# Projection stage: one gate piece first and one in the middle, tap 2 by ScalarE and GpSimd for three blocks of four, squares of odd head blocks by ScalarE

## The chip, the cores and the metric

The kernel runs on all 8 cores of one Trainium2 chip. Each core has TensorE (PE in the profile; its weight loads are PEld), VectorE (DVE), ScalarE (ACT), GpSimd (POOL) and SyncE (SP), which work on queues of their own and wait for each other by semaphores. The metric is the device time of the slowest core, in microseconds. Every core computes one prompt sequence and one eighth of the samples, so all run the same program on other data.

## The reference

A decoder step of two layers over a prompt group and a sample group. Layer 0 mixes tokens by a gated delta rule, layer 1 by pooling windows; each is followed by a gated feed-forward part with a short convolution. Only the input projection of layer 0 matters here:

```python
proj = jnp.einsum('bld,de->ble', h, w_in)
qkv = proj[..., :GDN_CONV_CH]                       # 3072 channels: q, k, v
z = proj[..., GDN_CONV_CH:GDN_CONV_CH + GDN_VAL]    # 1024 gate channels
qkv_c, conv_new = causal_dwconv(conv_prev, qkv, conv_w)   # 4 taps per channel
qkv_c = jax.nn.silu(qkv_c.astype(jnp.float32))
q = l2norm(q) * (GDN_DK ** -0.5); k = l2norm(k)     # sums of squares over a head
o = o * jax.nn.silu(z...)                            # later
```

Channels lie on the 128 partitions, tokens along the row. So q, k and v are 24 blocks of 128 channels (blocks 0 to 15 are q and k, the head blocks whose squares are needed), and the gate is blocks 24 to 31.

## The kernel before, in words

The tokens of a core are cut into six tiles: 272, four times 384, and 256 with 128 sample tokens (the last). A tile goes through projection (P), delta rule in chunks, output projection, feed-forward 0, pooling mixer (M), feed-forward 1. Every engine walks the same program order, written out by hand: the stages are generators that yield after each step, and all engines' queues are built from them in the same interleaving. The projections of tiles 0 and 1 stand alone ahead of the loop. The projection of tile k+2 is interleaved with the pooling mixer of tile k, item by item (`pe_proj(pe, k + 2, k)` and its twins): at item m each engine first does its mixer step m, then its projection step.

A projection has 32 items, one for each block, in the order of `P_MIXED`, a list of weight pieces of two blocks each. Pieces 12 to 15 are the gate. The last tile uses another list, `P_GATES`. Pieces come from HBM into seven slots in the order of the list, six pieces ahead, so the list also sets the order of the DMAs.

For a block of q, k or v, TensorE puts eight matmuls into one of five PSUM banks (L930; gate blocks L921). ScalarE writes the last tap into an accumulator in SBUF (L969). VectorE adds taps 2, 1 and 0 in place (L1028), each waiting for the one before; tap 0 frees the bank. For blocks that `split` names, ScalarE writes tap 2 to a buffer beside it instead (L973, three buffers), VectorE does taps 1 and 0 only, and GpSimd adds the buffer (L891). Two items later ScalarE applies silu (L954), after tap 0 or, for split blocks, after GpSimd's sum. From item 12 on GpSimd squares the head block of twelve items before (L896), for the sums over a head that TensorE takes in the next stage. Gate blocks take one ScalarE silu (L978).

The mixer's part in these stages: VectorE's norms (L1456, items 0 to 3), GpSimd's 20 window sums (L1431, items 0 to 12), VectorE's means (L1482, at items 5, 9, 12 and 14), TensorE's group maps (L1506) and VectorE's updates of the residual (L1465, items 9 to 19), squares of the updated residual one item later (L804 on GpSimd, L812 on ScalarE), the row factor of the next norm by ScalarE at item 24 (L833, L835), and VectorE's eight norms (L841) at items 26 to 29, which the next stage's first matmuls read.

## Time and profile before

| | us |
|---|---|
| median of 3 runs | 2214.42 (2210.67 to 2217.96) |
| the profiled execution | 2220.36 |
| span of its slowest core (core 5) | 2218.8 |
| spans of its other cores | 2201.0 to 2214.9 |
| mean granted TensorE clock, cores 0 to 3 / 4 to 7 | 0.92 / 0.91 |
| busy on core 5: PE / DVE / ACT / POOL | 1855.6 / 1479.3 / 1206.5 / 922.1 |

Where the page says "idle before <- X", the engine stood still in front of instructions of this group, and X is what it waited for last. The granted clock is a share of full speed.

### The profile page before, as it was taken

What the parts mean: (1) busy time and instruction counts of PE and PEld (TensorE: products, weight loads), DVE (VectorE), ACT (ScalarE), POOL (GpSimd) and SP (SyncE); (2) the same over time, 40 slices, a digit from 0 to 9 for tenths busy, and PEclk for the clock granted to TensorE, in tenths of its full rate; (3) what the DMA queues carried; (4) which work ended last, traced back from release to release, by engine and by line L of the source; (5) the groups of instructions that cost most, each with busy time, mean ns of one, the idle gap of its engine ahead of it and who ended that gap; (6) DMA issues with size and microseconds to landing.
All of it is one profiled execution on the core that took longest, in us unless ns stands there. A gap on an engine that the chain in (4) does not pass through costs nothing.

```text
span 2218.8 us, 46662 instructions; the slowest of 8 cores (2201.0 to 2218.8 us)
## 1 busy us (share of the span) xinstructions
PE 1855.6 (84%) x14974; PEld 1231.7 (56%) x14974; DVE 1479.3 (67%) x2559; ACT 1206.5 (54%) x2397; POOL 922.1 (42%) x1135
## 2 busy tenths in 40 slices
PE   4667877777888998999898999896998969989497
PEld 2444565645655554665554565564565635468285
DVE  2454667577656777856778856759758667667484
ACT  3434657548537647746647746645754625346173
POOL 3520634345433555432455433442423354523632
PEclk9765899989998999999999999998999979989689
DMA  9991787648998766887565667753444446985254
GB/s 172 152 106 38 157 160 136 137 136 153 188 197 207 148 201 149 179 183 236 145 211 153 176 174 178 192 190 107 148 156 163 151 143 235 304 289 183 95 169 141
DMA packets 112394, 373.77 MB, mean 168 GB/s; under 512 B 12816, under 2 KB 14864, under 8 KB 111376
## 3 DMA queue, kind: packets, MB, share of 16 engines
q1 hardware_dynamic: 83968, 272.12, 37.4%
q0 software_dynamic: 28192, 98.68, 30.0%
q8 instruction: 129, 2.11, 0.4%
q14 instruction: 105, 0.86, 0.1%
HBM read 411.62 MB, written 70.90 MB: 217 GB/s over the span
## 4 chain that ended last, share of the span: by engine, by line
PE 53%; DVE 15%; issue 12%; ACT 9%; DMA 6%; POOL 4%; DVEq 0%; ACTq 0%; SPq 0%; POOLq 0%
PE pb L930 23%; PE pb L1325 12%; DVE arena L1028 6%; PE pb L1735 4%; PE pb L1567 2%; PE pb L932 2%; PE pb L921 2%; PE pb L1722 2%; DMA WS<-wts 2%; DVE U L841 2%; PE pb L823 1%; ACT arena L1824 1%; ACT arena L1238 1%; DVE arena L1902 1%; DMA w<-WS 1%
## 5 line engine op out<-in xcount | busy, mean ns | idle before, releaser
L930 PE MATMUL pb<-U,WS 128*128 128x386 bf16 (+5 forms) x5376 | 984.7, 322 | 56.7 <-DVE arena L1028 37.9
L1028 DVE SCALAR_TENSOR_TENSOR arena<-pb,vecs_sb,arena 128x384 f32<-128x384 f32 (+3 forms) x1428 | 822.0, 601 | 201.1 <-ACT arena L1238 101.8
L930 PEld LDWEIGHTS pb<-U,WS 128*128 128x128 bf16 x5376 | 521.9, 101 | 343.4 <-issue 107.2
L1238 ACT ACTIVATE arena<-pb,vecs_sb 128x384 f32<-128x384 f32 (+2 forms) x528 | 345.2, 659 | 240.8 <-PE pb L930 213.2
L1302 POOL TENSOR_TENSOR arena<-arena 128x384 bf16<-128x384 f32 (+2 forms) x264 | 241.4, 915 | 463.2 <-ACT arena L1252 403.7
L1824 ACT ACTIVATE arena<-pb 128x512 bf16<-128x512 f32 (+1 forms) x461 | 259.9, 581 | 264.7 <-PE pb L1735 175.8
L1325 PE MATMUL pb<-arena,WS 128*128 128x384 bf16 (+1 forms) x2112 | 378.6, 320 | 9.1 <-DMA WS<-w 5.2
L1325 PEld LDWEIGHTS pb<-arena,WS 128*128 128x128 bf16 x2112 | 197.2, 98 | 108.9 <-issue 12.9
L1917 DVE TENSOR_TENSOR arena<-pb,msk 128x512 bf16<-128x512 f32 (+1 forms) x238 | 156.8, 671 | 122.7 <-PE pb L1722 120.5
L717 POOL DMA_DIRECT2D WS<-wts x182 | 105.3, 580 | 269.1 <-PE pb L1325 70.9
L804 POOL TENSOR_TENSOR sqF<-xT 128x384 bf16<-128x384 f32 (+1 forms) x120 | 100.6, 840 | 260.7 <-DVE xT L1361 178.9
L812 ACT ACTIVATE sqF<-xT 128x384 bf16<-128x384 f32 (+1 forms) x120 | 60.0, 502 | 224.8 <-DVE xT L1361 113.6
L1735 PE MATMUL pb<-arena 128*128 128x128 bf16 (+1 forms) x1472 | 148.1, 230 | 37.5 <-DVE arena L1917 17.9
L932 PE MATMUL pb<-U,WS 128*128 128x128 bf16 x896 | 169.5, 235 | 0.0
L1735 PEld LDWEIGHTS pb<-arena 128*128 128x128 bf16 (+1 forms) x1472 | 107.7, 102 | 87.1 <-issue 62.1
L1361 DVE TENSOR_TENSOR xT<-pb,xT 128x384 f32<-128x384 f32 (+1 forms) x96 | 51.6, 538 | 128.6 <-PE pb L1325 127.7
L1252 ACT ACTIVATE arena<-arena 128x384 f32<-128x384 f32 (+2 forms) x264 | 132.8, 503 | 2.3 <-DVE arena L1028 1.7
L1431 POOL TENSOR_TENSOR arena<-arena 128x398 f32<-128x398 f32 (+13 forms) x140 | 109.0, 811 | 30.8 <-DVE arena L1456 19.8
L823 PE MATMUL pb<-sqF,ones_m 128*128 128x384 bf16 (+1 forms) x240 | 67.8, 345 | 47.3 <-POOL sqF L804 39.5
L1722 PE MATMUL pb<-arena 128*128 128x128 bf16 (+1 forms) x808 | 80.5, 228 | 22.4 <-ACT arena L1824 14.3
L891 POOL TENSOR_TENSOR arena<-arena 128x384 f32<-128x384 f32 (+1 forms) x60 | 57.5, 959 | 98.6 <-DVE arena L1028 96.5
L954 ACT ACTIVATE arena<-arena 128x384 bf16<-128x384 f32 (+2 forms) x144 | 69.8, 486 | 52.6 <-POOL arena L891 34.2
(178 smaller groups left out, 2253.7 us busy)
## 6 DMA issues: line engine op xcount, KB each, us to landing
WS<-w SPq DMA_DIRECT2D x264, 512.0 KB, 4.5
WS<-wts POOLq DMA_DIRECT2D x120, 512.0 KB, 8.5
WS<-w SPq DMA_DIRECT2D x130, 352.0 KB, 3.7
w<-WS SPq DMA_DIRECT2D x48, 512.0 KB, 7.1
WS<-wts POOLq DMA_DIRECT2D x62, 352.0 KB, 6.8
w<-WS SPq DMA_DIRECT2D x32, 352.0 KB, 6.0
w<-wts POOLq DMA_DIRECT2D x17, 512.0 KB, 18.8
xT<-xin SPq DMA_DIRECT2D x20, 384.0 KB, 12.3
```

Source lines behind the costliest of these rows:

```text
L930: i = pe.e.matmul(pb[:, 0:nP + H], lhsT=w, rhs=xn[:, 0:nP + H], start=(kc == 0), stop=(kc == 7), skip_group_check=st.last)
L932: i = pe.e.matmul(groups(pb, nP + H, 16, H)[:, :, H:], lhsT=w, rhs=S8(xn[:, nP + H:nP + H + 128]), start=False, stop=(kc == 7), skip_group ...
L1028: return dve.e.scalar_tensor_tensor(out=acc, in0=pb[:, tap:tap + n], scalar=w, in1=acc, op0=ALU.mult, op1=ALU.add)
L1238: act.e.activation(out=self.acc(k, sg, s), in_=pb[:, 2:2 + st.wide(2)], func=AF.Identity, bias=self.vcol(fcb, fc), scale=self.vcol(fcw, 2 ...
L1252: act.e.activation(out=self.gate(k, sg, i), in_=self.acc(k, sg, 2 * i), func=AF.Silu).then_inc(*S["silu"].mark(k, sg, i))
L1302: ins = pool.e.tensor_tensor(out=h[:, 0:st.nP], in0=sa[:, 0:st.nP], in1=acc[:, 0:st.nP], op=ALU.mult)
L1325: ins = pe.e.matmul(pb[:, 0:n], lhsT=w[:, j, :], rhs=b["hT"][:, i, 0:n], start=(i == 0), stop=(i == 21))
L1431: pool.e.tensor_tensor(out=sl(dst, lo, WW), in0=sl(src, lo, WW), in1=sl(src, lo - sh, WW - sh), op=ALU.add).then_inc(*S["win"].mark(k, g, ...
L1722: i = mm(p[0:L, sl(hh)], lhsT=v["LI"][0:L, sl(h)], rhs=idb if lev == 1 else B[0:L, sl(h)], start=True, stop=True)
L1735: i = mm(p[0:L, sl(hh)], lhsT=a[0:L, sl(h)], rhs=c[0:L, sl(h)], start=True, stop=True)
L1824: cp = lambda out, in_, sc=1.0: act.e.activation(out=out, in_=in_, func=AF.Copy, scale=sc)
L1917: tt(out=h3(out[0:L, cs], L), in0=h3(P()[0:L, 0:4 * L], L), in1=m, op=ALU.mult).then_inc(*mark(k, "A", j, "-" + name))
```

## The change

The list of pieces becomes one gate piece, eight pieces of heads (blocks 0 to 15), one gate piece, the other four of v, two gate pieces. `split` takes in blocks 1, 2 and 3 of every four, 18 of 24 in place of 12, in all tiles but the last, and the three buffers go round among them. The squares of head blocks with an odd number move from GpSimd to ScalarE, except in the last tile, with a semaphore of their own.

```diff
-P_MIXED = (12, 13) + tuple(range(12)) + (14, 15)
+P_MIXED = (12,) + tuple(range(8)) + (13,) + tuple(range(8, 12)) + (14, 15)
...
-                    pool.e.tensor_tensor(out=acc, in0=acc, in1=b["spt"][c // 2 % 3][:, 0:n], op=ALU.add).then_inc(*S["ad"].mark(k, c))
-                if 0 <= idx - SQH_SLOT < 16:
+                    pool.e.tensor_tensor(out=acc, in0=acc, in1=self.tap_2(k, c), op=ALU.add).then_inc(*S["ad"].mark(k, c))
+                if 0 <= idx - SQH_SLOT < 16 and not self.sq_by_act(k, idx - SQH_SLOT):
...
+    def sq_by_act(self, k, c):
+
+        return not TILES[k].last and c % 2 == 1
+
     def split(self, k, c):
 
-        return not TILES[k].last and c % 2 == 1
+        return not TILES[k].last and c % 4 > 0
+
+    def tap_2(self, k, c):
+
+        spt = self.b["spt"]
+        return spt[(c - c // 4 - 1) % 3][:, 0:TILES[k].NT]
...
-                        if fc >= 6:
-                            act.wait_ge(S["ad"], k, fc - 6)
-                        act.e.activation(out=b["spt"][fc // 2 % 3][:, 0:n], in_=pb[:, 2:2 + n], func=AF.Copy, scale=self.vcol("gcw", 48 + fc)).then_inc(*S["t2"].mark(k, fc))
+                        if fc >= 5:
+                            act.wait_ge(S["ad"], k, fc - 4)
+                        act.e.activation(out=self.tap_2(k, fc), in_=pb[:, 2:2 + n], func=AF.Copy, scale=self.vcol("gcw", 48 + fc)).then_inc(*S["t2"].mark(k, fc))
...
+                if 0 <= idx - SQH_SLOT < 16 and self.sq_by_act(k, idx - SQH_SLOT):
+                    c = idx - SQH_SLOT
+                    act.wait_ge(S["silu"], k, "P", c)
+                    act.e.activation(out=b["sq16"][:, c, 0:n], in_=b["QKVZ"][:, c, 0:n], func=AF.Square).then_inc(*S["sqk"].mark(k, c))
...
-            pe.wait_ge(S["sqh"], k, 15)
+            pe.wait_ge(S["sqh"], k, 15 if st.last else 14)
+            if not st.last:
+                pe.wait_ge(S["sqk"], k, 15)
```

The lines of the changed kernel up to L932 keep their numbers. Behind them silu L954 becomes L963, the last tap L969 L978, tap 2 L973 L982, the gate L978 L987, VectorE's tap L1028 L1041, the window sum L1431 L1446, and ScalarE's new square is L991.

TensorE in the projection of tile 1 (L921 gate blocks, eight matmuls each; L930 the others), before:

```order
L921 MATMUL pb<-U,WS 128x384 x32
L930 MATMUL pb<-U,WS 128x387 x192
L921 MATMUL pb<-U,WS 128x384 x32
L1038 MATMUL pb<-wba_sb,U 128x16 x24
```

and now:

```order
L921 MATMUL pb<-U,WS 128x384 x16
L930 MATMUL pb<-U,WS 128x387 x128
L921 MATMUL pb<-U,WS 128x384 x16
L930 MATMUL pb<-U,WS 128x387 x64
L921 MATMUL pb<-U,WS 128x384 x32
L1051 MATMUL pb<-wba_sb,U 128x16 x24
```

Two of the four gate blocks that stood ahead of the heads now stand after sixteen of them.

GpSimd in the mixed stage of tile 3, from the mixer's first copy to the first square of a head block, before:

```order
L1393 COPY arena<-HP 128x8x15
L1431 TENSOR_TENSOR arena<-arena 128x398 x2
L1431 TENSOR_TENSOR arena<-arena 128x396 x2
L1431 TENSOR_TENSOR arena<-arena 128x392 x2
L1431 TENSOR_TENSOR arena<-arena 128x384 x2
L1431 TENSOR_TENSOR arena<-arena 128x398 x2
L1431 TENSOR_TENSOR arena<-arena 128x396 x2
L891 TENSOR_TENSOR arena<-arena 128x384
L1431 TENSOR_TENSOR arena<-arena 128x392 x2
L1431 TENSOR_TENSOR arena<-arena 128x398
L891 TENSOR_TENSOR arena<-arena 128x384
L1431 TENSOR_TENSOR arena<-arena 128x398
```

and now, from the ninth window sum on:

```order
L1446 TENSOR_TENSOR arena<-arena 128x398
L891 TENSOR_TENSOR arena<-arena 128x384
L1446 TENSOR_TENSOR arena<-arena 128x398
L1446 TENSOR_TENSOR arena<-arena 128x396
L891 TENSOR_TENSOR arena<-arena 128x384
L1446 TENSOR_TENSOR arena<-arena 128x396
L891 TENSOR_TENSOR arena<-arena 128x384
L1446 TENSOR_TENSOR arena<-arena 128x392 x2
L1446 TENSOR_TENSOR arena<-arena 128x398
L891 TENSOR_TENSOR arena<-arena 128x384
L1446 TENSOR_TENSOR arena<-arena 128x398
```

The first eight window sums are unmoved ahead of it. Between the ninth and the sixteenth now stand four sums of blocks (L891) where two stood; up to the last window sum there are six in place of three.

ScalarE in the same stage, items 18 to 20 (L969 last tap, L973 tap 2, L954 silu, L812 square of the residual), before:

```order
L812 ACTIVATE sqF<-xT 128x384
L969 ACTIVATE arena<-pb,vecs_sb 128x384
L954 ACTIVATE arena<-arena 128x384
L969 ACTIVATE arena<-pb,vecs_sb 128x384
L973 ACTIVATE arena<-pb,vecs_sb 128x384
L954 ACTIVATE arena<-arena 128x384
L812 ACTIVATE sqF<-xT 128x384
L969 ACTIVATE arena<-pb,vecs_sb 128x384
```

and now, from the end of item 17 on:

```order
L963 ACTIVATE arena<-arena 128x384
L991 ACTIVATE arena<-arena 128x384
L812 ACTIVATE sqF<-xT 128x384
L987 ACTIVATE arena<-pb 128x384 x2
L991 ACTIVATE arena<-arena 128x384
L812 ACTIVATE sqF<-xT 128x384
L978 ACTIVATE arena<-pb,vecs_sb 128x384
L963 ACTIVATE arena<-arena 128x384
```

Between the two squares of the residual (items 18 and 20) stood the last taps, a tap 2 and silus of two blocks; now two gate silus and one square of a head block stand there.

## Rows read from the trace of the kernel before

**Rows 1.** Busy us by stage: PE, PEld, DVE, ACT, POOL, clock, DMA share, GB/s.
```profile
32.00:75.00 43.00, 37.39 (x280) 26.23 (x280) 31.48 (x69) 26.93 (x69) 26.67 (x43) 0.94 0.97 162
210.00:261.00 51.00, 48.96 (x288) 27.50 (x286) 36.47 (x63) 33.41 (x69) 27.44 (x34) 0.90 0.56 131
455.00:522.00 67.00, 52.76 (x309) 29.19 (x310) 53.55 (x107) 37.82 (x76) 43.45 (x59) 0.93 0.45 112
522.00:655.00 133.00, 106.08 (x1039) 82.89 (x1037) 80.74 (x160) 74.65 (x144) 58.68 (x84) 0.94 1.03 191
798.00:864.00 66.00, 53.44 (x327) 29.40 (x326) 56.53 (x98) 40.37 (x80) 48.72 (x60) 0.98 0.52 150
1136.00:1200.00 64.00, 54.16 (x312) 29.17 (x312) 55.11 (x93) 40.34 (x80) 47.54 (x58) 0.94 0.53 155
```
**Rows 2.** Groups of instructions, 798 to 864: busy us, mean ns, idle before and releaser.
```profile
L1028 DVE SCALAR_TENSOR_TENSOR arena<-pb,vecs_sb,arena 128x384 f32<-128x384 f32 x60 | 36.1, 614 | 8.1 <-ACT arena L969 3.6 <-ACT arena L973 0.7
L1482 DVE SCALAR_TENSOR_TENSOR U<-arena 128x384 bf16<-128x384 f32 x8 | 6.4, 846 | 0.0
...
L1431 POOL TENSOR_TENSOR arena<-arena 128x398 f32<-128x398 f32 (+3 forms) x20 | 17.0, 876 | 3.8 <-DVE arena L1456 2.7 <-DVE U L1482 1.1
L896 POOL TENSOR_TENSOR arena<-arena 128x384 bf16<-128x384 bf16 x16 | 13.6, 860 | 0.0
L891 POOL TENSOR_TENSOR arena<-arena 128x384 f32<-128x384 f32 x12 | 12.3, 1024 | 10.6 <-DVE arena L1028 10.5
...
L973 ACT ACTIVATE arena<-pb,vecs_sb 128x384 f32<-128x384 f32 x12 | 7.0, 580 | 0.0
L833 ACT ACT_TABLE_LOAD x1 | 1.3, 1283 | 0.0
```
**Rows 3.** Timeline of VectorE, tile 3's mixed stage: start, us, what, idle before.
```profile
807.80 2.06 DVE L1028 SCALAR_TENSOR_TENSOR arena<-pb,vecs_sb,arena 128x384 f32<-128x384 f32 x3 [2.10 <-ACT arena L969]
...
842.10 0.61 DVE L1465 SCALAR_TENSOR_TENSOR xT<-pb,vecs_sb,xT 128x384 f32<-128x384 f32 x1
842.62 7.80 DVE L1028 SCALAR_TENSOR_TENSOR arena<-pb,vecs_sb,arena 128x384 f32<-128x384 f32 x12
851.91 2.06 DVE L1028 SCALAR_TENSOR_TENSOR arena<-pb,vecs_sb,arena 128x384 f32<-128x384 f32 x3 [1.49 <-ACT arena L969]
854.69 1.34 DVE L1028 SCALAR_TENSOR_TENSOR arena<-pb,vecs_sb,arena 128x384 f32<-128x384 f32 x2 [0.72 <-ACT arena L973]
...
861.26 2.18 DVE L841 SCALAR_TENSOR_TENSOR U<-xT,vecs_sb,pb 128x384 bf16<-128x384 f32 x4
```
**Rows 4.** Timeline of VectorE, tile 2's mixed stage, its first taps.
```profile
463.97 1.34 DVE L1028 SCALAR_TENSOR_TENSOR arena<-pb,vecs_sb,arena 128x384 f32<-128x384 f32 x2 [5.92 <-ACT arena L969]
```
**Rows 5.** Timeline of VectorE and of TensorE, tile 1's projection.
```profile
238.66 7.04 DVE L1028 SCALAR_TENSOR_TENSOR arena<-pb,vecs_sb,arena 128x384 f32<-128x384 f32 x11
...
236.15 11.67 PE L930 MATMUL pb<-U,WS 128*128 128x387 bf16 x69
...
224.99 10.34 PE L930 MATMUL pb<-U,WS 128*128 128x387 bf16 x51
```
**Rows 6.** Timeline of ScalarE, tile 3's mixed stage, from item 20 on.
```profile
842.80 0.52 ACT L812 ACTIVATE sqF<-xT 128x384 bf16<-128x384 f32 x1 [1.35 <-DVE xT L1465]
843.23 0.56 ACT L969 ACTIVATE arena<-pb,vecs_sb 128x384 f32<-128x384 f32 x1
843.69 0.51 ACT L954 ACTIVATE arena<-arena 128x384 bf16<-128x384 f32 x1
844.11 0.57 ACT L969 ACTIVATE arena<-pb,vecs_sb 128x384 f32<-128x384 f32 x1
```
**Rows 7.** Timeline of TensorE, tile 0's projection, the last weight piece.
```profile
72.55 2.03 PE L921 MATMUL pb<-U,WS 128*128 128x272 bf16 x16 [1.21 <-DMA WS<-wts]
```
**Rows 8.** Busy us of two stretches of tile 3's stage, columns as in rows 1.
```profile
802.00:814.00 12.00, 12.00 (x69) 6.85 (x68) 9.42 (x17) 6.66 (x13) 11.27 (x14) 0.91 0.64 213
814.00:826.00 12.00, 10.38 (x61) 5.64 (x59) 11.22 (x19) 7.58 (x17) 10.64 (x13) 1.00 0.44 145
```

More of the change, by code:

```diff
@@ L91 @@
     "xh": "the right edge of a normed tile is kept",
-    "sqP": "GpSimd's squares of a block", "sqh": "the squares of head blocks", "hal": "the left edge of a normed tile", "inj": "a sample's state stands before its tokens in PSUM",
+    "sqP": "GpSimd's squares of a block", "sqh": "GpSimd's squares of head blocks", "sqk": "ScalarE's squares of head blocks", "hal": "the left edge of a normed tile", "inj": "a sample's state stands before its tokens in PSUM",
     "spl": "a step of the decay factors' split", "h": "a gated tile", "ad": "tap 2 is added to a projection tile", "tl": "a tail is kept", "win": "a step of the window sums", "cpool": "a GpSimd step of a chunk", "iniP": "constants",
```

## The prediction

> **What bounds the kernel now.** I read the busy time of each engine by stage first, since the share over the whole run (PE 84%) is a mean of stages with different limits. The change touches the projection of tiles 0 to 4 only. Tiles 0 and 1 have theirs alone, near 32 to 75 and 210 to 261 us; tiles 2, 3 and 4 have theirs interleaved with the pooling mixer of the tile two before (455 to 522, 798 to 864, 1136 to 1200). In [rows 1] the three mixed stages show VectorE busy 53.6 to 56.5 us of 64 to 67, TensorE 52.8 to 54.2, ScalarE only 38 to 40, GpSimd 43 to 49. That is no verdict yet, so the second view is the groups of the stage of tile 3 [rows 2]: 60 taps (L1028) hold VectorE for 36.1 us. The third is VectorE's timeline there [rows 3]. After the first tap at 807.80 it hardly stops: the two stops worth naming are 1.49 and 0.72 us near 850. The stage ends with VectorE's four last norms at 861.26, and TensorE's next stage needs those. So in a mixed stage VectorE ends last.
>
> Two unit prices come out of these rows. Three taps on one block take 2.06 us with a last one of 0.62, so a tap that follows a tap of its own block starts 0.72 us after it. In tile 1, eleven taps take 7.04 us [rows 5]: ten steps of 0.642, or 3.21 for two blocks (one of three taps, one of two). Three of those five steps are 0.72, so the other two are 0.53. A 3-tap block costs 1.97 us and a 2-tap block 1.25.
>
> Tile 1's own projection is different. TensorE is busy 48.96 of 51.00 us [rows 1] and has 1.33 us per block at full clock: 69 matmuls in 11.67 us are 0.167 each [rows 5]. In a stretch at 0.81 it has 1.60 (51 matmuls in 10.34 us). VectorE's 1.61 per block is just behind. Tile 0's projection runs with its DMA engines 0.97 busy, and its last weight piece arrives so that TensorE waits 1.21 us for it at 72.55 [rows 7].
>
> **The change part by part.** The sum is made per stage against the profiled execution (2220.4 us, span 2218.8), 6 us above the median of the runs shown; the difference is then taken from the median.
>
> *Tap 2 off VectorE for six more blocks a tile.* Each is a step of 0.72, so 4.3 us less on VectorE in a stage. It adds six ScalarE copies (0.580 each, L973) and six GpSimd sums (1.02 each, L891) [rows 2]. ScalarE starts the next instruction 0.42 to 0.46 us after the last one [rows 6], so six copies take 2.7 us of its queue. The added wait (the copy waits for the sum of the block four before) costs nothing: the silu of that block, which waits for the same sum, stands earlier in ScalarE's queue.
>
> *One gate piece less ahead of the heads.* The first head block is now item 2 of TensorE's order in place of item 4: 2 x 1.33 = 2.7 us earlier. VectorE has nothing to do before its first tap for 2.10 us in tile 3 [rows 3] and for 5.92 us in tile 2 [rows 4]. In tile 3 the block will be ready a little after the sixth norm, and a stop of 0.4 stays, so 1.7 us are gained; in tile 2 all 2.7.
>
> *The gate piece in the middle* (items 18 and 19). Now, at item 20, ScalarE first squares the residual block that VectorE's L1465 has just updated (842.10 to 842.71), at 842.80, and then makes the next block's first term, 843.23 to 843.79 [rows 6]. VectorE fills that time with taps of the block at item 19: twelve taps start at 842.62 [rows 3]. With gates at 18 and 19 there are no such taps, and VectorE stands from 842.71 to about 843.9. Cost 1.2 us in each mixed stage, nothing in tiles 0 and 1.
>
> *Squares of odd head blocks on ScalarE.* Eight squares leave GpSimd (0.860 each, L896, so 6.9 us; with 6.1 of new sums its total hardly moves) and join ScalarE at 0.44 each, 3.5 us. They stand between silus at items 13 to 27. In items 20 to 27 of a mixed stage ScalarE gains two copies and four squares, 2.6 us. It also does the row factor of the next norm there with two table loads, and those are the waits of 1.49 and 0.72 on L969 and L973 in [rows 3]. Lower bound 0 (ScalarE has idle time, 26 us of 66), upper bound all 2.6. I take 0.9, nearer the low end, because the waits now are 2.2 us and the queue ahead of them grows by about one square and one copy.
>
> The sum: tiles 3 and 4 each 4.3 + 1.7 - 1.2 - 0.9 = 3.9 us; tile 2 4.3 + 2.7 - 1.2 - 0.9 = 4.9. Tile 1: VectorE's mean block falls from 1.61 to 1.43 (5.72 for four), below or near TensorE's 1.33 to 1.60, so TensorE's 2.0 us of idle time [rows 1] can go but no more; 2.0. Tile 0: its pieces come at the pace of the DMA engines; 0. In all 3.9 + 3.9 + 4.9 + 2.0 = 14.7 us, so 2214.4 - 14.7 = 2199.7, or 2205.7 for the profiled execution. What follows a stage starts by its end, so I carry the sum through.
>
> Two rules were weighed against this. ScalarE squares L812 at 842.80 between copies and silus, and the next instructions start 0.43 and 0.46 us later with no table load between [rows 6]. The Trainium skill (ScalarE: Activation LUTs, "Table sets: the hidden batching unit") says that functions load as sets and that a switch to a function of another set costs a load of about 2.7 us. If squares and silus lay in different sets, that would be an estimate of 16 x 2.7 = 43 us a stage; the trace shows one set.
>
> The means of the pooling mixer (L1482) take 0.846 us on average where a tap of the same size takes 0.614 [rows 2]. The Trainium skill (SBUF — State Buffer, "SBUF: two separate sides") says that a VectorE instruction with two SBUF inputs and a GpSimd instruction that reads SBUF shut each other out for the whole instruction. The trace agrees in sign; taps read PSUM and are not slowed. With three more sums in that part the rule would add at most about 3 x 1.0 us to a mixed stage.
>
> **The rivals.**
> *GpSimd's queue holds the mixer back.* Up to item 12 it has the 20 window sums (17.0 us), and it is busy 11.27 and 10.64 us of two stretches of 12 [rows 8]. Three more sums of 1.0 stand in front of the last windows and of the silus that wait for them. By hand its lag stays inside the blocks that VectorE has in stock, but with little room. If the 2.9 us show in each mixed stage: 14.7 - 8.7 = 6.0, so 2208.4.
> *Weights decide after tile 2.* Between 522 and 655 the DMA engines are 1.03 busy [rows 1]. If weights land there by the clock and not by TensorE's progress, the gains of tiles 1 and 2 (6.9) vanish: 2206.6. Against it: each load waits for a slot that TensorE frees, so the loads shift too.
> *ScalarE takes VectorE's place* (the other side). Fourteen instructions more a tile, 6.3 us at 0.45. If its queue, stalled on GpSimd's sums, sets the pace through the stage, each mixed stage of tiles 3 and 4 is 6.3 - 1.7 = 4.6 longer, tile 2's 3.6, tile 1's 4.3: 17 us slower, 2231.5. It decides once VectorE waits for L969 and L973 some 6 us more per stage than the 4.3 now [rows 2]. Against it: ScalarE is busy 40 of 66 us.
> *A table load at each change between square and silu.* At the 1.28 us of a load [rows 2], 16 x 1.28 = 20.5 us in five stages: about 2317. [Rows 6] speak against it.
>
> **How the numbers follow.** Chances: forecast 0.60, GpSimd 0.17, weights 0.13, ScalarE 0.09, tables 0.01. Best case: no cost from the two ScalarE terms (2.1 us in each of three stages) and the last 1.2 us of tile 0, 14.7 + 6.3 + 1.2 = 22.2, so 2192. Worst case of the forecast with its neighbours: the rest of the queue (1.7) and GpSimd (2.9) in three stages, 14.7 - 13.8 = 0.9, so 2213.5. The range is 2191 to 2214. A measurement of this kernel can tell about 0.3%, 6.6 us, from no change. Faster by more: 0.56 of the forecast, half of GpSimd's, most of the weights' case, 0.72 together. Within: 0.18. Slower: 0.10.
>
> **What would show it.** Right: L1028 with 54 instructions in a mixed stage and about 32.5 us; the stop before the first tap under 0.6 us in tile 3 and near 3.3 in tile 2; a stop of about 1.2 before the first tap at item 20; mixed stages 4 to 5 us shorter; tile 1's 2 us shorter. Wrong: VectorE's waits for L969 and L973 above 8 us in a mixed stage, means that wait for window sums, a granted clock that falls in these stages, or weights that TensorE waits for behind tile 2.

## The result, and the profile after

| | before | after |
|---|---|---|
| median (us) | 2212.2 (7 runs) | 2207.46 (7 runs) |
| ratio, 95% interval | | 0.9967 (0.9955 to 0.9979) |
| the profiled execution | 2220.36 | 2204.86 |
| span of its slowest core | 2218.8 (core 5) | 2203.3 (core 4) |

By the ratio the kernel became 0.33% faster, 7.3 us (4.6 to 10.0 by the interval), which puts it at 2204.9 beside 2212.2. The forecast was 14.7 us, 2199.7. So the sign was right and the range (2191 to 2214) held the time, but half of the sum did not come, and that the range held it is owed to its width. The ratios in this document leave out executions in which one die ran at a lower clock than the other, while the median after (2207.46) still has two of them in it, so ratios are compared. The profiled execution of before (2220.36) lay above all its timed runs (2210.58 to 2217.96), and the two spans are 15.5 us apart, twice the timed difference. So no loss or gain is read from the spans.

In place of them I measured each stage in the trace, on all eight cores: from the first gate matmul of a projection to the eighth matmul of what TensorE computes behind it. For tiles 2 to 4 that is the first group that has used all eight norms of VectorE. In tile 1 the end is the first matmul with the weights of the next stage. The table has the median over the cores in us, worked out from the start times in the traces.

| | tile 1 | tile 2 | tile 3 | tile 4 | sum against before |
|---|---|---|---|---|---|
| before | 57.8 | 67.7 | 63.3 | 63.4 | |
| after | 55.2 | 65.3 | 61.9 | 61.7 | -8.1 |
| forecast | -2.0 | -4.9 | -3.9 | -3.9 | -14.7 |

The stages' sum, -8.1, fits the timed -7.3 (with the mean over the cores in place of the median it is -6.8). So the gain was not lost behind the stages; it is missing within the three mixed ones, which gave 5.5 us of the 12.7 forecast. Tile 1 gave what was forecast or a little more: 2.6 us by the median, 2.1 by the mean.

The stage of tile 3 shows where. First its groups in the changed kernel (busy us, mean ns of one, idle time before them and its releasers); L1041 is the tap, L1497 the means, L1446 the window sums, L891 GpSimd's sums of tap 2, L896 its squares of head blocks, L963 ScalarE's silus, L991 its new squares. The window takes in one tap of the next stage.

```profile
L1041 DVE SCALAR_TENSOR_TENSOR arena<-pb,vecs_sb,arena 128x384 f32<-128x384 f32 x55 | 33.2, 614 | 9.1 <-ACT arena L978 4.2 <-ACT arena L982 1.1 <-ACT arena L1253 0.5
L891 POOL TENSOR_TENSOR arena<-arena 128x384 f32<-128x384 f32 x18 | 18.5, 1029 | 10.7 <-DVE arena L1041 9.4 <-ACT arena L963 1.3
L1446 POOL TENSOR_TENSOR arena<-arena 128x398 f32<-128x398 f32 (+3 forms) x20 | 17.9, 922 | 3.0 <-DVE arena L1471 3.0
L963 ACT ACTIVATE arena<-arena 128x384 bf16<-128x384 f32 x24 | 12.6, 525 | 9.9 <-POOL arena L891 9.8
L1497 DVE SCALAR_TENSOR_TENSOR U<-arena 128x384 bf16<-128x384 f32 x8 | 7.9, 1029 | 0.0
L991 ACT ACTIVATE arena<-arena 128x384 bf16<-128x384 bf16 x8 | 4.2, 524 | 0.0
```

Against [rows 2] the taps fell from 36.1 us to 32.6 (54 of the 55), as forecast. The means rose from 6.4 to 7.9 us, 1029 ns each in place of 846, with no idle time ahead of them. GpSimd's window sums also became slower, 922 ns in place of 876. The squares (L991) have no table load beside them.

VectorE's timeline of that stage (start, us, what, idle time before it):

```profile
795.53 2.06 DVE L1041 SCALAR_TENSOR_TENSOR arena<-pb,vecs_sb,arena 128x384 f32<-128x384 f32 x3 [0.43 <-ACT arena L978]
...
801.05 1.95 DVE L1497 SCALAR_TENSOR_TENSOR U<-arena 128x384 bf16<-128x384 f32 x2
...
808.08 1.34 DVE L1041 SCALAR_TENSOR_TENSOR arena<-pb,vecs_sb,arena 128x384 f32<-128x384 f32 x2 [0.43 <-ACT arena L982]
809.33 1.98 DVE L1497 SCALAR_TENSOR_TENSOR U<-arena 128x384 bf16<-128x384 f32 x2
...
816.74 2.08 DVE L1497 SCALAR_TENSOR_TENSOR U<-arena 128x384 bf16<-128x384 f32 x2
...
821.76 1.92 DVE L1497 SCALAR_TENSOR_TENSOR U<-arena 128x384 bf16<-128x384 f32 x2
...
833.20 5.81 DVE L1041 SCALAR_TENSOR_TENSOR arena<-pb,vecs_sb,arena 128x384 f32<-128x384 f32 x9 [1.19 <-ACT arena L978]
841.63 2.06 DVE L1041 SCALAR_TENSOR_TENSOR arena<-pb,vecs_sb,arena 128x384 f32<-128x384 f32 x3 [2.62 <-ACT arena L978]
844.40 1.34 DVE L1041 SCALAR_TENSOR_TENSOR arena<-pb,vecs_sb,arena 128x384 f32<-128x384 f32 x2 [0.72 <-ACT arena L982]
...
850.25 2.18 DVE L841 SCALAR_TENSOR_TENSOR U<-xT,vecs_sb,pb 128x384 bf16<-128x384 f32 x4
```

Read against [rows 3]: the stop before the first tap is 0.43 us where it was 2.10. A stop of 1.19 us stands at item 20 where there was none. The stops near item 24 are 2.62 + 0.72 where they were 1.49 + 0.72. Two things are in no term of the sum: the four pairs of means at 1.92 to 2.08 us each, and a stop of 0.43 us at 808.08, where ScalarE's tap 2 (L982) came late. Added up: -4.3 - 1.7 + 1.2 + 1.1 + 1.5 + 0.4 = -1.8; the stage became 1.4 shorter.

GpSimd's timeline beside the last two pairs of means:

```profile
815.47 1.65 POOL L1446 TENSOR_TENSOR arena<-arena 128x398 f32<-128x398 f32 x2
817.09 1.31 POOL L891 TENSOR_TENSOR arena<-arena 128x384 f32<-128x384 f32 x1
818.36 1.14 POOL L896 TENSOR_TENSOR arena<-arena 128x384 bf16<-128x384 bf16 x1
820.22 1.00 POOL L891 TENSOR_TENSOR arena<-arena 128x384 f32<-128x384 f32 x1 [0.72 <-DVE arena L1041]
821.17 0.83 POOL L804 TENSOR_TENSOR sqF<-xT 128x384 bf16<-128x384 f32 x1
821.99 1.27 POOL L891 TENSOR_TENSOR arena<-arena 128x384 f32<-128x384 f32 x1
```

The sums that meet a means instruction take 1.31 and 1.27 us, the one at 820.22, which meets none, 1.00. Both engines are slower in that moment.

One thing more shows only when the cores are read one by one. In tiles 3 and 4 of the kernel before, no core had TensorE at half clock (1.2 GHz) ahead of the last 9 us of the stage. In the changed kernel every core has it for 3.4 us, some 21 to 25 us into the stage; the few cores of later runs that lack this stretch have stages of the same length, so it costs nothing that can be seen. But on five of the sixteen (cores 2 and 6 in tile 3, cores 3, 6 and 7 in tile 4) a second stretch of 6.8 us follows, at some 34 to 42 us, and there the stage is 0.9 to 1.2 us longer: VectorE's stop at item 20 is 1.98 to 2.16 us in place of 1.19, and the stop near item 24 2.33 in place of 2.62. Core 6 in tile 3, its stage starting at 780.34 (VectorE, then the busy time by engine with the granted clock, 0.53):

```profile
823.87 3.31 DVE L1041 SCALAR_TENSOR_TENSOR arena<-pb,vecs_sb,arena 128x384 f32<-128x384 f32 x5 [2.16 <-ACT arena L978]
...
815.00:822.00 7.00, 5.62 (x21) 2.43 (x19) 6.29 (x12) 6.06 (x14) 4.74 (x7) 0.53 0.01 4
```

The median hides this; over all cores it adds 0.3 us to tile 3 and 0.4 to tile 4. Tile 2 has its own case of it. Its stage begins at half clock, for 3 us or for nearly 6. Where it is nearly 6, the first tap comes 1.2 to 1.5 us later and the stage is about as much longer. In the changed kernel that is core 4 alone (66.6 us), in the kernel before no core.

### The profile page after: what moved, and what is told of

Read it like the earlier page. It is cut to its first block, busy times and chain, and to the rows that moved or that the text cites. A ratio compares the mean times of both kernels' runs of the same rounds, so it can differ in the third digit from the quotient of the medians.

```text
span 2203.3 us, 46727 instructions; the slowest of 8 cores (2186.3 to 2203.3 us)
## 1 busy us (share of the span) xinstructions
PE 1850.1 (84%) x14974; PEld 1228.4 (56%) x14974; DVE 1466.8 (67%) x2529; ACT 1231.7 (56%) x2467; POOL 921.4 (42%) x1125
## 3 DMA queue, kind: packets, MB, share of 16 engines
q8 instruction: 129, 2.11, 0.4%
## 4 chain that ended last, share of the span: by engine, by line
PE 56%; DVE 13%; issue 11%; ACT 10%; DMA 6%; POOL 4%; DVEq 0%; ACTq 0%; SPq 0%; POOLq 0%
PE pb L930 25%; PE pb L1340 12%; DVE arena L1041 4%; PE pb L1750 4%; PE pb L1582 3%; PE pb L932 2%; PE pb L921 2%; DMA WS<-wts 2%; PE pb L1737 2%; DVE U L841 2%; PE pb L823 1%; ACT arena L1253 1%; ACT arena L1839 1%; DVE U L1497 1%; DVE arena L1917 1%
## 5 line engine op out<-in xcount | busy, mean ns | idle before, releaser
L930 PE MATMUL pb<-U,WS 128*128 128x386 bf16 (+5 forms) x5376 | 977.1, 321 | 52.3 <-DVE arena L1041 33.5
L1041 DVE SCALAR_TENSOR_TENSOR arena<-pb,vecs_sb,arena 128x384 f32<-128x384 f32 (+3 forms) x1398 | 804.4, 601 | 197.4 <-ACT arena L1253 99.8
L930 PEld LDWEIGHTS pb<-U,WS 128*128 128x128 bf16 x5376 | 520.5, 100 | 333.9 <-issue 105.9
L812 ACT ACTIVATE sqF<-xT 128x384 bf16<-128x384 f32 (+1 forms) x120 | 60.0, 502 | 212.9 <-DVE xT L1376 113.7
L932 PE MATMUL pb<-U,WS 128*128 128x128 bf16 x896 | 164.7, 231 | 0.0
L1750 PEld LDWEIGHTS pb<-arena 128*128 128x128 bf16 (+1 forms) x1472 | 106.0, 101 | 87.8 <-issue 63.4
L891 POOL TENSOR_TENSOR arena<-arena 128x384 f32<-128x384 f32 (+1 forms) x90 | 86.5, 963 | 100.8 <-DVE arena L1041 95.8
L1446 POOL TENSOR_TENSOR arena<-arena 128x398 f32<-128x398 f32 (+13 forms) x140 | 110.9, 823 | 22.7 <-DVE arena L1471 19.7
L963 ACT ACTIVATE arena<-arena 128x384 bf16<-128x384 f32 (+2 forms) x144 | 70.6, 491 | 46.4 <-POOL arena L891 34.3
```

The costliest lines, as they stand in the source:

```text
L930: i = pe.e.matmul(pb[:, 0:nP + H], lhsT=w, rhs=xn[:, 0:nP + H], start=(kc == 0), stop=(kc == 7), skip_group_check=st.last)
L932: i = pe.e.matmul(groups(pb, nP + H, 16, H)[:, :, H:], lhsT=w, rhs=S8(xn[:, nP + H:nP + H + 128]), start=False, stop=(kc == 7), skip_group ...
L1041: return dve.e.scalar_tensor_tensor(out=acc, in0=pb[:, tap:tap + n], scalar=w, in1=acc, op0=ALU.mult, op1=ALU.add)
L1446: pool.e.tensor_tensor(out=sl(dst, lo, WW), in0=sl(src, lo, WW), in1=sl(src, lo - sh, WW - sh), op=ALU.add).then_inc(*S["win"].mark(k, g, ...
L1750: i = mm(p[0:L, sl(hh)], lhsT=a[0:L, sl(h)], rhs=c[0:L, sl(h)], start=True, stop=True)
```

## The experiments

All are timed against the kernel before on the same chip. "Stages" are the four values of the table above, tiles 1 to 4. The intervals reach 2 to 5 us to either side, so two changed kernels whose ratios are closer than that are not told apart by their times.

The expectations weigh two readings of the missing half. In the "port theory" VectorE's means and GpSimd's instructions hold each other up. In the "queue theory" ScalarE's longer queue makes VectorE wait. The first expectation measures a stage to the first matmul of the decay factors, so its lengths are 2 to 3 us shorter than in the table, in tile 1 9 us.

### The three parts, each alone

The first run has only the new list of pieces:

```diff
-P_MIXED = (12, 13) + tuple(range(12)) + (14, 15)
+P_MIXED = (12,) + tuple(range(8)) + (13,) + tuple(range(8, 12)) + (14, 15)
```

> Only the new order of weight pieces; taps, sums and squares as before. Stage lengths are from TensorE's first gate matmul to the first matmul of the decay factors (before: 65.3, 60.2, 61.2 us in tiles 2, 3, 4; 49.2 in tile 1; changed kernel: 63.1, 58.9, 59.5 and 47.0). Port theory (the missing 2 us a stage went to VectorE's means, which shut out and are shut out by GpSimd's sums): the early start gives 2.7 us in tile 2 and 1.7 in tiles 3 and 4, the stop at item 20 takes 1.2 back, the means keep their 0.85 us: mixed stages 1.5, 0.5 and 0.5 us shorter, tile 1 about 2 shorter, 4.5 us in all. Queue theory (ScalarE's longer queue took it): the same lengths, as ScalarE has nothing more to do here; so this run prices the order for both.

Measured: ratio 0.9998 (0.9985 to 1.0011); stages 56.9, 68.3, 62.4, 62.4. The means took 767 ns.

The second has only the 18 split blocks (`return not TILES[k].last and c % 4 > 0`, with the buffers to go with it):

> Only tap 2 of blocks 1, 2 and 3 of every four moved; order and squares as before. Port theory: taps give 4.3 us a mixed stage, the means grow from 0.85 to about 1.03 us each (1.5 us for eight), waits near item 24 grow by 0.5: mixed stages about 2 us shorter, tile 1 about 2, 8 us in all. Queue theory: the means stay at 0.85 us, VectorE waits 2 us more for ScalarE's L978 and L982 than the 4.3 of before.

Measured: ratio 0.9984 (0.9973 to 0.9994); stages 57.1, 66.5, 62.5, 62.6. The means rose to 975 ns.

The third has only the odd squares on ScalarE:

> Only the squares of odd head blocks moved to ScalarE. Port theory: GpSimd has fewer instructions beside the means at items 12 and 14, so these get a little shorter (below 0.85 us), and the waits near item 24 grow by about 0.5: mixed stages within 0.5 us of before, nothing in all. Queue theory: mixed stages 1 to 2 us longer each, 3 to 6 us slower in all, all of it as waits of VectorE for ScalarE.

Measured: ratio 1.0012 (0.9999 to 1.0025); stages 57.6, 68.7, 63.7, 63.8. VectorE's stop near item 24 rose from 1.49 to 1.91 us, and the means stayed at 846 ns.

What follows: the split is what slows the means. The three alone sum to about -4.1 us over the stages (-2.2, -3.5 and +1.6), together they give -8.1; by the ratios it is -1.3 us against -7.3. Tile by tile it is less simple. In tiles 3 and 4 the parts do add up: -1.3 and -1.4 us alone, -1.4 and -1.7 together. The rest lies in tiles 1 and 2, with -1.8 and +0.4 alone against -2.6 and -2.4 together. Some of that is the clock: the long stretch at half clock at the start of tile 2's stage stands on six cores of the third run and two of the first, and on one of the changed kernel. The next two runs look for the pairing.

### Without the gate piece in the middle

```diff
-P_MIXED = (12,) + tuple(range(8)) + (13,) + tuple(range(8, 12)) + (14, 15)
+P_MIXED = (12,) + tuple(range(12)) + (13, 14, 15)
```

> The changed kernel with one gate piece first and three last, none in the middle. Both theories: the stop of 1.2 us before the taps at item 20 goes in each mixed stage, as VectorE then has the taps of the block at item 19; mixed stages 1.2 us shorter than in the changed kernel, 3 to 4 us in all, so about 11 us faster than before. If the middle piece also gave TensorE and VectorE room that is lost now, the gain is smaller and shows as VectorE waiting elsewhere.

Measured: ratio 0.9997 (0.9985 to 1.0010), so some 6.6 us slower than the changed kernel (the stages have 4.6 of it); stages 54.9, 66.7, 64.4, 62.7. By my sum this run should have been faster by 1.2 us in each mixed stage. VectorE's stop at item 20 did shrink, from 1.19 to 0.41 us, but its norms ended no earlier, since the stops near item 24 grew. And the stage then did not end on VectorE. TensorE's timeline at its end, and the busy time by engine (PE, PEld, DVE, ACT, POOL, granted clock, DMA share, GB/s) of two stretches:

```profile
854.29 4.28 DVE L841 SCALAR_TENSOR_TENSOR U<-xT,vecs_sb,pb 128x384 bf16<-128x384 f32 x8
...
845.27 4.23 PE L921 MATMUL pb<-U,WS 128*128 128x384 bf16 x24
851.75 1.80 PE L921 MATMUL pb<-U,WS 128*128 128x384 bf16 x8 [2.25 <-DVE arena L1041]
854.53 5.23 PE L921 MATMUL pb<-U,WS 128*128 128x384 bf16 x16 [0.98 <-DVE arena L1041]
859.59 0.75 PE L1051 MATMUL pb<-wba_sb,U 128*128 128x16 bf16 x24
...
834.60:847.00 12.40, 12.40 (x76) 7.19 (x74) 11.04 (x20) 11.14 (x26) 11.16 (x16) 1.00 0.42 87
847.00:860.00 13.00, 9.77 (x56) 4.74 (x54) 7.55 (x15) 9.20 (x18) 5.63 (x8) 0.74 0.84 175
```

The first row is VectorE's norms. All six remaining gate blocks stand at the end. TensorE ran through three of them, then waited 2.25 and 0.98 us for banks that VectorE's taps free. The granted clock was 1.00 before and 0.74 over the stretch with these waits: the last 16 gate matmuls took 5.23 us, 0.33 each, the lower level (1.2 GHz), where the ones before took 0.176 (4.23 / 24). The norms ended at 858.6 and TensorE was still busy until 860.3. The changed kernel has only four gate blocks at the end; its last of them, and its stretch of 842 to 850:

```profile
848.18 1.47 PE L921 MATMUL pb<-U,WS 128*128 128x384 bf16 x8 [0.82 <-DVE arena L1041]
...
842.00:850.00 8.00, 5.93 (x52) 3.23 (x50) 6.76 (x13) 7.62 (x17) 3.03 (x4) 1.00 0.92 208
```

There the wait is 0.82 us and the clock stays at 1.00. The other cores of this run tell what the half clock is worth. Cores 1 and 2 had it at some 35 to 42 us into tile 3's stage and not at its end. The last gate matmuls of core 1 in tile 3:

```profile
853.06 2.79 PE L921 MATMUL pb<-U,WS 128*128 128x384 bf16 x16 [1.30 <-DVE arena L1041]
```

The same 16 matmuls take 2.79 us in place of 5.23, and the stage is 62.0 and 62.1 us on these two cores against 64.4 to 64.5 on the other six. In tile 4 six cores kept the clock at the end (62.7) and two did not (65.1). So half clock in the tail costs 2.4 us. All sixteen stages of tiles 3 and 4 in this run have a second stretch at half clock, at 35 to 42 us or in the tail; of the changed kernel's sixteen only five have one, none of them in the tail. Where both have it at 35 to 42 us, this run is 0.7 to 1.1 us shorter in tile 3 and equal in tile 4. So the piece in the middle costs a stop of at most 1.2 us, as forecast, and gives more back, and what it gives is for the most part clock: with it the stretch is rarer and falls where it costs less. That gain had no term in my sum.

### All squares left on GpSimd

```diff
-        return not TILES[k].last and c % 2 == 1
+        return False
```

> The changed kernel with all squares of head blocks left on GpSimd: the new order and the 18 split blocks alone. The squares alone cost 1.6 us over four stages when nothing else was changed, and the three parts alone sum to a ratio of 0.9994 by their runs where the whole gives 0.9967. Two readings. The squares are needed in the whole: GpSimd with 18 sums and 16 squares (18.5 + 13.8 us beside 18 us of window sums) lags behind TensorE from item 13 on, ScalarE's silus wait for late sums, VectorE's stops on ScalarE grow, and the ratio is 0.9975 or above. The squares are a cost in the whole too: VectorE's stop at item 24 falls from 2.6 to 2.0 us or less, the means are no slower than 1.03 us, each mixed stage is 0.5 to 1 us shorter, and the ratio is 0.9950 to 0.9963.

Measured: ratio 1.0010 (0.9995 to 1.0025), some 9.5 us slower than the changed kernel; stages 56.9, 68.9, 62.4, 62.1. The first reading holds. Alone the squares on ScalarE are a small cost (the third run); beside 18 sums in the new order they are a gain. The stages have 6.2 of the 9.5 us: 1.7, 3.6, 0.5 and 0.4. Of the 3.6 in tile 2 up to 1.5 are again the clock at the start of the stage, long on five cores (68.9 to 69.0 us; 67.4 to 68.0 on the others). Beside 18 sums in the old order (the second run) there was a gain with all squares on GpSimd (3.5 us over the stages). Groups of this kernel in the stage of tile 3, VectorE's stop near item 24 there, and the last stretch of tile 2's stage:

```profile
L963 ACT ACTIVATE arena<-arena 128x384 bf16<-128x384 f32 x24 | 12.6, 523 | 12.3 <-POOL arena L891 12.2
L1495 DVE SCALAR_TENSOR_TENSOR U<-arena 128x384 bf16<-128x384 f32 x8 | 7.5, 979 | 0.0
...
851.78 2.06 DVE L1041 SCALAR_TENSOR_TENSOR arena<-pb,vecs_sb,arena 128x384 f32<-128x384 f32 x3 [3.53 <-ACT arena L978]
...
510.00:526.60 16.60, 14.10 (x106) 8.26 (x104) 11.36 (x22) 12.80 (x26) 14.80 (x20) 1.00 0.89 161
```

GpSimd is busy 14.80 of 16.60 us (in the changed kernel 10.03 of the last 14.30); ScalarE's silus wait 12.2 us for its sums where they waited 9.8; and what ScalarE owes VectorE comes late, 3.53 us in place of 2.62.

### What slows the means

The changed kernel without GpSimd's sums; tap 2 of the split blocks is then missing from the output:

```diff
-                    pool.wait_ge(S["cv"], k, "P", c, 0)
-                    pool.e.tensor_tensor(out=acc, in0=acc, in1=self.tap_2(k, c), op=ALU.add).then_inc(*S["ad"].mark(k, c))
```

> The changed kernel without GpSimd's sums of tap 2 (the convolution then lacks tap 2 in the split blocks; everything else is issued as before). ScalarE's silus wait for tap 0 in all blocks. It prices the sums alone. Port theory (the two microseconds missing in a mixed stage went to the means of the pooling mixer, L1497, which GpSimd's sums slow down, and to sums that come late): the means fall from 1.03 us to 0.75 or less, the stop of 0.43 us on tap 2 at the second head block goes, each mixed stage is 2 us shorter than in the changed kernel, and the time lies 5 to 8 us below it, a ratio to the kernel before near 0.994. Queue theory (ScalarE's longer queue took them): the means may fall, but VectorE's stop near item 24 stays at 2.6 us or grows by what the means give back, and the time is within 2 us of the changed kernel, ratio 0.996 to 0.997.

Measured: ratio 0.9926 (0.9905 to 0.9947), about 9 us below the changed kernel, on two executions; stages 53.6, 61.3, 58.2, 59.6, so 2.1 to 4.0 us shorter in a mixed stage. The 2.1 is tile 4, where seven cores had a stretch of 6.8 us at half clock; the eighth has 58.2, 3.5 us shorter. VectorE and GpSimd in tile 3's stage (here L1488 means, L1437 window sums, L892 squares of head blocks):

```profile
811.00 1.02 DVE L1488 SCALAR_TENSOR_TENSOR U<-arena 128x384 bf16<-128x384 f32 x2
...
814.96 2.11 DVE L1488 SCALAR_TENSOR_TENSOR U<-arena 128x384 bf16<-128x384 f32 x2
...
834.73 2.06 DVE L1032 SCALAR_TENSOR_TENSOR arena<-pb,vecs_sb,arena 128x384 f32<-128x384 f32 x3 [2.32 <-ACT arena L971]
...
807.82 1.65 POOL L1437 TENSOR_TENSOR arena<-arena 128x398 f32<-128x398 f32 x2
809.43 0.82 POOL L892 TENSOR_TENSOR arena<-arena 128x384 bf16<-128x384 bf16 x1
813.94 0.83 POOL L804 TENSOR_TENSOR sqF<-xT 128x384 bf16<-128x384 f32 x1 [3.69 <-ACT arena L956]
814.73 1.93 POOL L892 TENSOR_TENSOR arena<-arena 128x384 bf16<-128x384 bf16 x2
```

Three of the four pairs take 1.02 us: at 811.00 GpSimd is idle (from 810.25 to 813.94). The fourth takes 2.11, and just there, from 814.73 on, GpSimd has two squares. So a pair costs 1.02 us alone and about 2 us when GpSimd works beside it. The Trainium skill (SBUF — State Buffer, "SBUF: two separate sides") describes an exclusive lock between a GpSimd instruction that reads SBUF and a VectorE instruction with two SBUF inputs, held for the whole instruction. The pairs of 1.02 and 2.11 us agree with it.

If so, what counts is whether GpSimd works in that moment, not at what. Two runs moved GpSimd's squares four items back, out of the way of the last two pairs; first in the kernel before:

```diff
-                if 0 <= idx - SQH_SLOT < 16:
-                    c = idx - SQH_SLOT
+                slot = SQH_SLOT if TILES[k].last else 16
+                if 0 <= idx - slot < 16:
+                    c = idx - slot
```

> The kernel before with one edit: in all tiles but the last GpSimd's squares of head blocks begin at item 16 in place of item 12, so that they do not stand beside the means of items 12 and 14. Port theory: the mean duration of the means falls from 0.85 us towards 0.62 (1 to 1.6 us less in a mixed stage), VectorE's norms come that much earlier, and the time falls by 2 to 4 us, ratio 0.998 to 0.999. Queue theory: a mixed stage is not shorter, since what VectorE gains ahead of item 16 it waits for ScalarE at item 24 (stops of 1.49 and 0.72 us grow by 1 us or more); ratio 1.000.

Measured: 2216.57 and 2217.13 us, against a median of 2210.16 for the kernel before: slower by some 0.3%, on two values only. Stages 59.9, 65.9, 63.3, 63.4. Then the same edit in the changed kernel:

> The changed kernel with GpSimd's squares (the even head blocks) begun at item 16 in place of 12 in all tiles but the last; ScalarE's squares are not moved. Port theory: the means lose the part of their 1.03 us that stands beside these squares (pairs at items 12 and 14), 0.5 to 1 us less in a mixed stage, and the time falls by 1.5 to 3 us under the changed kernel, ratio near 0.9955. Queue theory: what is gained there is lost again at VectorE's stop near item 24, ratio 0.9967.

Measured: ratio 0.9970 (0.9959 to 0.9982), as the changed kernel; stages 54.5, 64.2, 61.9, 62.8. Both expectations of shorter means fell: they stayed at 848 and 1024 ns. VectorE and GpSimd in the kernel with late squares, from before (L1483 means, L1432 window sums):

```profile
822.98 1.82 DVE L1483 SCALAR_TENSOR_TENSOR U<-arena 128x384 bf16<-128x384 f32 x2
...
820.76 1.66 POOL L1432 TENSOR_TENSOR arena<-arena 128x398 f32<-128x398 f32 x2
823.21 1.17 POOL L891 TENSOR_TENSOR arena<-arena 128x384 f32<-128x384 f32 x1 [0.80 <-DVE arena L1029]
827.45 0.83 POOL L804 TENSOR_TENSOR sqF<-xT 128x384 bf16<-128x384 f32 x1 [3.07 <-DVE xT L1466]
```

The squares are gone from there, and the pair still takes 1.82 us. One sum (L891) is left beside it. It waited for VectorE's own tap 0 (L1029) and starts at 823.21, 0.23 us into the pair. So the sum is not beside the means by chance: VectorE's last tap releases it just as VectorE turns to them, at the last two pairs of this kernel and of the kernel before. That the kernel before became slower by this edit has a trace too: behind tile 3's projection TensorE's sums over heads wait 1.1 us for the last squares (L897), and tile 1's stage became 2.1 us longer.

```profile
L1048 PE MATMUL pb<-ones,arena 128*128 128x1 bf16 x48 | 1.3, 163 | 1.1 <-POOL arena L897 1.1
```

The next run tests that reading. It keeps 18 split blocks, but the blocks ahead of the last two pairs (9 and 11) are whole:

```diff
+SPLIT = [c for c in range(24) if c not in (1, 3, 5, 7, 9, 11)]
...
-        return not TILES[k].last and c % 4 > 0
+        return not TILES[k].last and c in SPLIT
```

> The changed kernel with the same number of split blocks (18) at other places: blocks 1, 3, 5, 7, 9 and 11 are whole (three taps on VectorE), all others split. The means of items 5, 9, 12 and 14 come behind the taps of blocks 2, 6, 9 and 11; so the last two pairs now follow a whole block, for which GpSimd has no sum to start, and before item 13 there are 6 sums in place of 9. Overlap theory (a means instruction stands still while a GpSimd instruction runs, so what counts is how many GpSimd instructions run at that moment): at least the pairs of items 12 and 14 fall from 2.0 us to 1.1 to 1.3 each, the window sums come earlier, a mixed stage is 1.5 to 2.5 us shorter than in the changed kernel, and the ratio is 0.993 to 0.995. Queue theory: from item 12 on ScalarE has three copies more ahead of the row factor, VectorE's stop near item 24 grows from 2.6 us by about what the means give back, and the ratio stays at 0.9965 or above.

Measured: ratio 0.9984 (0.9963 to 1.0004); stages 55.5, 66.3, 62.0, 61.9. Its groups and VectorE's timeline in tile 3's stage (L1498 means, L1042 taps):

```profile
L1498 DVE SCALAR_TENSOR_TENSOR U<-arena 128x384 bf16<-128x384 f32 x8 | 5.5, 732 | 0.0
...
818.62 1.70 DVE L1498 SCALAR_TENSOR_TENSOR U<-arena 128x384 bf16<-128x384 f32 x2
...
823.99 1.18 DVE L1498 SCALAR_TENSOR_TENSOR U<-arena 128x384 bf16<-128x384 f32 x2
...
834.95 2.69 DVE L1042 SCALAR_TENSOR_TENSOR arena<-pb,vecs_sb,arena 128x384 f32<-128x384 f32 x4 [1.66 <-ACT arena L983]
838.07 2.69 DVE L1042 SCALAR_TENSOR_TENSOR arena<-pb,vecs_sb,arena 128x384 f32<-128x384 f32 x4 [0.43 <-ACT arena L983]
843.56 1.34 DVE L1042 SCALAR_TENSOR_TENSOR arena<-pb,vecs_sb,arena 128x384 f32<-128x384 f32 x2 [2.80 <-ACT arena L983]
846.34 1.34 DVE L1042 SCALAR_TENSOR_TENSOR arena<-pb,vecs_sb,arena 128x384 f32<-128x384 f32 x2 [1.44 <-ACT arena L983]
```

Both theories are half right. The means fell from 7.9 to 5.5 us. The last two pairs, behind whole blocks now, gave 1.1 of the 2.4 us (the last takes 1.18, the pair behind block 9 still 1.70). The first two gave 1.3, although they still follow split blocks; they took 1.51 and 1.15 us, with six sums in place of nine in GpSimd's queue ahead of item 13. But the stops on ScalarE behind item 19 rose from 4.53 us (1.19 + 2.62 + 0.72) to 6.33, and the stage is as long as in the changed kernel. Where all four pairs follow a whole block:

> As the run with odd whole blocks, but whole are 2, 3, 6, 7, 9 and 11: all four pairs of means follow a whole block. If the start of a sum right behind tap 0 is what meets the means, all four pairs fall to 1.1 to 1.7 us (the first two can still meet window sums, which GpSimd makes one after the other there), and the stage is as short as with odd whole blocks or 0.5 us shorter; ratio 0.993 to 0.995. Two whole blocks side by side can cost a stop of VectorE's queue or TensorE a bank; if they do, this one is 0.5 to 1 us a stage longer. Queue theory: ratio 0.9965 or above here too.

Measured: ratio 0.9972 (0.9954 to 0.9989); stages 55.1, 64.7, 63.1, 63.0. The means took 871 ns, with pairs of 2.31, 1.47, 1.70 and 1.18 us. A whole block ahead helps only the last pairs. The first two are longer behind whole blocks (2.31 and 1.47) than behind split ones in the run before (1.51 and 1.15); they come while GpSimd makes window sums one behind the other, and meet those.

### ScalarE's queue ahead of its row factor

> The changed kernel with the squares of head blocks 9 and 11 given back to GpSimd; they stand in ScalarE's queue at items 21 and 23, just ahead of the row factor and its two table loads. Queue theory: VectorE's stop near item 24 (2.62 us in the changed kernel, 1.49 before) falls by 0.5 to 0.9 us, and so does the stage; the time falls by 1.5 to 2.5 us, ratio near 0.9955. Port theory: that stop is filled from other causes, VectorE's last norms end no earlier, and the ratio stays at 0.9967.

```diff
-        return not TILES[k].last and c % 2 == 1
+        return not TILES[k].last and c % 2 == 1 and c not in (9, 11)
```

Measured: ratio 0.9963 (0.9948 to 0.9977); stages 54.5, 65.0, 61.8, 61.3. VectorE's stop near item 24 fell from 2.62 to 2.16 us, but its stop at item 20 was 2.16 in place of 1.19 on the core shown by the profile. That is the clock: four cores have the second stretch at half clock in tile 3 (62.2 to 62.3 us), and on the four without it the stop is 1.19 and the stage 61.3 to 61.4, 0.5 us shorter than in the changed kernel, as the queue theory said. The time cannot be told from the changed kernel's. The last kernel takes both cures, with 2, 6, 9, 11, 18 and 20 whole:

> The changed kernel with 18 split blocks, whole are 2, 6, 9 and 11 (so that all four pairs of means follow a whole block) and 18 and 20 (so that ScalarE has no more copies ahead of its row factor at item 24 than in the changed kernel), and with the squares of blocks 9 and 11 given back to GpSimd. The run with odd whole blocks had the means at 0.73 us in place of 1.03 (2.4 us less in the stage of tile 3), but VectorE's stops on ScalarE behind item 19 rose from 4.5 to 6.3 us, so the stage was as long as in the changed kernel. If these are two costs that can be had separately, the means stay at 0.75 to 0.95 us, the stops behind item 19 come back to 4 to 4.5 us, the mixed stages are 1 to 2 us shorter than in the changed kernel and the ratio is 0.993 to 0.9955, faster than both kernels. If VectorE's progress ahead of item 20 is only lent (TensorE or ScalarE sets when block 16 and block 20 are ready, whatever VectorE has left), the stops grow by what the means give back and the ratio is 0.9960 to 0.9970.

Measured: ratio 0.9964 (0.9952 to 0.9977); stages 54.6, 63.9, 61.3, 61.4. The means took 910 ns, the stops behind item 19 were 1.66 + 2.02 + 0.72 = 4.40 us. Both costs fell a little at once, and the stages are 0.3 to 1.4 us shorter in the trace. In the timed runs that cannot be told from the changed kernel.

## Why the prediction was right in sign and wrong in size

What held, by the prediction's own steps:

- **Taps.** Six steps of 0.72 us; 54 taps in 32.6 us, forecast 32.5.
- **Earlier start in tile 3.** The stop fell from 2.10 to 0.43 us, forecast 1.7. The median over the cores has the first tap 2.6 us nearer to the stage's start in tiles 2, 3 and 4, as the 2 x 1.33 said.
- **The stop at item 20**, 1.19 us (1.10 in tile 2), forecast 1.2; near 2.0 where TensorE's clock was at half.
- **ScalarE's queue near item 24**: 2.62 + 0.72 less 1.49 + 0.72 is 1.1, taken as 0.9.
- **Tile 1**: 2.6 us shorter over its segment (2.1 by the mean), forecast 2.0. **Tile 0**: its projection took 41.5 and 41.6 us, forecast no gain.
- **Weights** (rival). The gains of tiles 1 and 2 (2.6 and 2.4 us) are there in the stages, and without them the stages would have 3.1 us, less than the 4.6 to 10.0 of the timed runs. **Table loads** (rival): none beside the squares. **ScalarE as the bound** (rival): VectorE's waits for it rose by 1.0 us in tile 3 (4.2 + 1.1 against 3.6 + 0.7), not by 6.

What failed:

- **GpSimd's sums priced at zero.** The working counts six more sums and then nothing for them; "its total hardly moves" was read as "it costs nothing". The run without sums prices all 18 of them at 2.1 to 4.0 us in a mixed stage. In the changed kernel the means rose by 1.5 us in tile 3 (by 1.1 with the split alone), and a late tap 2 cost 0.43, a stop that the run without sums does not have: 1.9 us, half of that stage's forecast. In tile 2 the means and the small corrections between them took 1.4 us more (12.5 against 11.1, from the start of each pair to the next tap or update). In tile 4 the four pairs rose by 1.1 us, and the late tap 2 cost 0.42. That is 4.8 us of the 7.2 missing in the mixed stages. The prediction did name the rule and bounded it at 3.0 us a stage, with the sign that [rows 2] already showed in 846 against 614 ns, and then left it out of the sum. Even a third of that bound would have been nearer.
- **The rival on GpSimd's queue** gave a gain of 6.0 us, and 7.3 came. Its number was the better one, its mechanism only in part, so that is luck as much as sense: window sums did not wait behind the new ones for long; the means shut GpSimd out and were shut out.
- **Tile 2's earlier start, valued at 2.7 us.** Two of the eight norms that had stood ahead of the first tap now stand behind it. Those 0.90 us of work had been free. So the stop before the first tap fell from 5.92 to 4.1 to 4.3 us on seven cores (5.5 on the eighth), where the prediction had 3.3. The same move was netted out for tile 3 and not here.
- **The gate piece in the middle as a pure cost.** Its stop was priced right and its use was missing: without it the kernel is some 6.6 us slower, and 2.4 us longer in every stage of tiles 3 and 4 in whose tail the clock falls.
- **The odd squares on ScalarE as a pure cost.** True when they are moved alone (+1.6 us over the stages). With 18 sums on GpSimd and the new order they are worth 9.5 us by the ratios, 6.2 by the stages. The sum priced each part by the kernel before, one at a time. That the total was too high all the same would fit with these two parts' letting the taps' gain through rather than adding one of their own; that is a reading, and no run here separates it.
- **The granted clock**, a sign of being wrong in the prediction's own list, did fall in these stages, and no term of the sum had it: 0.3 and 0.4 us in tiles 3 and 4 by the mean over the cores. The sign that mixed stages would be 4 to 5 us shorter failed too: they were 1.4 to 2.4.

What stays open: how much of the 7.3 us belongs to each part, since in tiles 1 and 2 their effects do not add and the clock moves with them; no run pairs the squares with the order alone or with the split alone. What places the stretches at half clock is open as well, and so are the 2 to 3 us by which the times of the two runs without middle piece and without the squares differ more than their stages. Why the pair behind block 9 still takes 1.70 us in the run with odd whole blocks is not known.

## What to carry to other kernels

When work is moved to an engine that "has room", look at what runs beside it in that moment, not at its total: a pair of VectorE instructions that read only SBUF took up to 1.3 us more when GpSimd worked beside it. An instruction released by the very engine that turns to such work next is likely to meet it, as the last pairs here did. Do not simply add up parts of a change that share two queues: test the pairings, and ask of each "cost" what it would be without the others. And compare the same stage on all cores: where it has two lengths, look at the granted clock before any other cause.

## What the runs showed of the hardware

- Two VectorE instructions of 128x384 with SBUF inputs took 1.02 us with GpSimd idle, and 1.15 to 2.31 us beside its sums, squares or window sums (1.7 to 2.1 in most places). GpSimd's own sum took 1.17 to 1.31 us there in place of 1.00. The taps, which read PSUM and SBUF, stayed at 614 ns in every kernel.
- TensorE fell to half clock within a tail of gate blocks behind waits of 2.25 and 0.98 us: 0.33 us a matmul where 0.17 was the pace before, granted clock 0.74 over 13 us. On core 1 of the same run the same 16 matmuls behind a wait of 1.30 us took 2.79 us, at 1.00. In the changed kernel waits of 0.58 to 0.82 us between gate blocks left it at 1.00 in tile 3, and in the kernel before so did waits of 1.99, 0.59 and 1.54 us on the core shown, so the waits alone do not tell when it falls.
- A stretch of 6.8 us at half clock cost a mixed stage 2.4 us in its tail and 0.9 to 1.2 us ahead of item 20; one of 3.4 us near 23 us into the stage cost nothing that can be seen.
